# Two-layer hybrid decoder trunk: a new order of the first transfers, bank-by-bank turns with the last pair, and raw halves by layer and pair

### What does this kernel compute?

```python
def reference(x, positions, ...):
    ...
    for l in range(DEPTH):                       # DEPTH = 2
        h = rms_norm(x, norm_mix_pre[l])
        p = h @ w_in[l]                          # 2048 columns in, all heads' projections out
        dn_qkv, dn_z, dn_b, dn_a, p_pool, sq, sk, sv = jnp.split(p, IN_OFFSETS, axis=-1)
        y_dn = gated_deltanet(dn_qkv, dn_z, dn_b, dn_a, ...)
        y_pool = multiscale_pool(p_pool, pool_w[l], pool_scale[l])
        y_swa = swa_sink_attention(sq, sk, sv, swa_sinks[l], cos, sin)
        mix = jnp.concatenate([y_dn, y_pool, y_swa], axis=-1) @ w_out[l]
        x = x + rms_norm(mix, norm_mix_post[l])
        h = rms_norm(x, norm_ffn_pre[l])
        f = conv_glu_ffn(h, ffn_w_up[l], ffn_conv_w[l], ffn_conv_b[l], ffn_w_down[l])
        x = x + rms_norm(f, norm_ffn_post[l])
    return x
```

### Which lines change?

- At the beginning, x is loaded in halves of 1024 columns, and the first pair in four quarters between and behind them, each with a semaphore of its own. The gate weights, the second pair, most of the constants, the positions and 19 of the 24 tables follow on SyncE's queue. ScalarE issues only the identity and the five tables of layer 0's first norm, and starts on the quarters one by one. The angles, sines and the other parameters are worked on among the pairs of the head.
- The last pair of a sub-layer is multiplied bank by bank; the two first blocks of token tile 0 are turned ahead of those of tile 1; the order of the post-norm's steps on ScalarE and VectorE follows. In the down projection (and in the loaded halves it reads) the order of the quarters changes with it.
- A pair's raw half is chosen by layer and pair, (l + q) % 2, rather than by the pair alone; each pair's waits follow. Layer 1's gate weights get a semaphore of their own and are loaded at the start of layer 1's stream.

```diff
+        def slot(l, q):
+            return (l + q) % 2
...
+        def raw_part(l, q, s):
+            n = s % 2 * 2 + s // 2 if q >= P_DOWN else s
+            return raw[:, slot(l, q), n * 1024:(n + 1) * 1024]
...
         @blk.sync
         def _(sp):
-            for t in range(TT):
-                sp.dma_start(x[:, t, :], a["x"][0, t * P:(t + 1) * P, :]).then_inc(sem(f"x_in{t}"), 16)
+            x_half(0)
+            first_pair(0)
+            first_pair(1)
+            x_half(1)
+            first_pair(2)
+            first_pair(3)
             def pair(l, q, j, dst, src):
-                sp.wait_ge(lo_done, l * SUBS + 8 * j + (4 * q + 4))
-                sp.dma_start(dst, src).then_inc(landed[q % 2], 16)
+                sp.wait_ge(lo_done, l * SUBS + 8 * j + (4 * q if q < 3 else 4 * q + 4))
+                sp.dma_start(dst, src).then_inc(landed[slot(l, q)], 16)
...
                 sp.wait_ge(sem("mixed"), l + 1)
+                if l == 0:
+                    sp.dma_start(gw[:, 0:KT * NBA].rearrange("p (k n) -> p k n", n=NBA),
+                                 w_in[0, :, :, COL_BA:COL_BA + NBA]).then_inc(sem("first_gw"), 16)
+                    form_a(l, 2, 0, w_in, HEAD[1][0])
+                    sp.dma_start(const[:, P:C_ALL], a["consts"][:, P:C_ALL]).then_inc(sem("const_in"), 16)
+                    sp.dma_start(scr[:, 0, 0:T].bitcast(I32),
+                                 a["positions"].broadcast_to([P, T])).then_inc(sem("pos_in"), 16)
+                    for d, v in param_loads(1)[0] + param_loads(0)[1] + param_loads(1)[1]:
+                        sp.dma_start(d, v).then_inc(sem("params_in"), 16)
...
 # ScalarE
-            act.dma_start(const[:], a["consts"]).then_inc(sem("const_in"), 16)
...
-                for dst, src in loads:
-                    act.dma_start(dst, src).then_inc(sem("params_in"), 16)
+            act.dma_start(const[:, 0:P], a["consts"][:, 0:P]).then_inc(sem("ident_in"), 16)
+            for d, v in param_loads(0)[0]:
+                act.dma_start(d, v).then_inc(sem("first_par"), 16)
...
+                    for s in range(3):
+                        act.wait_ge(sem(f"first_in{s}"), 16)
+                        act.activation(w_hi[:, s, :], raw[:, 1, s * 1024:(s + 1) * 1024], ACT.Copy).then_inc(hi_done, 1)
+                        if s == 0:
+                            act.wait_ge(sem("par_ready"), 1)
+                            pre_norm(l, 0, R_PRE, (0,))
+                        if s == 1:
+                            pre_norm(l, 0, R_PRE, (1,))
...
                 for c in range(4):
                     square(0, c)
+                square(1, 0)
+                square(1, 1)
                 hi_next(0)
+                square(1, 2)
+                square(1, 3)
                 hi_next(1)
-                for c in range(4):
-                    square(1, c)
...
 # VectorE, norm_out
                 post_mean(l, f, 0)
-                lo_next(0)
+                weigh(l, f, 1, 0)
                 update(l, f, 0, 0)
+                weigh(l, f, 1, 1)
                 update(l, f, 0, 1)
-                for c in range(3):
-                    weigh(l, f, 1, c)
+                weigh(l, f, 1, 2)
+                update(l, f, 0, 2)
                 post_mean(l, f, 1)
                 weigh(l, f, 1, 3)
-                update(l, f, 0, 2)
                 dve.drain()
-                for c in range(3):
-                    update(l, f, 1, c)
+                update(l, f, 1, 0)
+                update(l, f, 1, 1)
+                lo_next(0)
...
 # VectorE, norm_in
-                    if b in (2, 3):
-                        late(b - 2, 3)
+                    if b == 1:
+                        late(1, 2)
+                    if b == 2:
+                        late(0, 3)
+                    if b == 3:
+                        late(1, 3)
...
 # TensorE
+            def turn_two(l, f):
+                for t in range(TT):
+                    for c in range(2):
+                        turn_half(l, f, c, t)
             def first_in(l):
-                turn(l, 0, 0)
-                turn(l, 0, 1)
+                turn_two(l, 0)
...
             def pair_b_last(l, q, j, m, f):
...
-                    for s in range(4):
+                    for c in range(4):
+                        for k in range(2):
+                            s, at_c = 2 * (c // 2) + k, slice(512 * (c % 2), 512 * (c % 2 + 1))
...
-            pe.wait_ge(sem("const_in"), 16)
-            pe.wait_ge(sem("params_in"), DEPTH * 16 * N_PARAM_DMAS)
+            pe.wait_ge(sem("ident_in"), 16)
+            pe.wait_ge(sem("first_par"), 16 * N_FIRST)
...
+            def late_turn():
+                pe.wait_ge(sem("params_in"), LATE_PARAMS)
...
                     if q == 2:
                         gate_turn(l)
+                        if l == 0:
+                            late_turn()
```

More of the change, by code:

```diff
@@ L735, in delta_pe, with param_loads @@
             turn(7, o_m).then_inc(sem("o_turned"), 1)
+        def param_loads(l):
+            dnc = a["dn_conv_w"].rearrange("l k (r c) -> l (k r) c", c=P)
+            fc = a["ffn_conv_w"].rearrange("l k (r c) -> l (k r) c", c=P)
+            fb = a["ffn_conv_b"].rearrange("l (r c) -> l r c", c=P)
+            first = [(rows1[r:r + n, l, :], v[l]) for r, n, v in (
+                (R_PRE, KT, a["norm_mix_pre"].rearrange("l (r c) -> l r c", c=P)),
+                (R_FFN, KT, a["norm_ffn_pre"].rearrange("l (r c) -> l r c", c=P)),
+                (R_DNC, DN_TAPS * DN_TILES, dnc),
+                (R_PS, NPOOL, a["pool_scale"].rearrange("l (r c) -> l r c", c=P)),
+                (R_DNW, 1, a["dn_norm_w"].rearrange("l (r c) -> l r c", c=P)))]
+            rest = [(rows2[p0:p0 + r1 - r0, l, b, :], src[l, r0:r1, :])
+                    for src, r0, r1, b, p0 in ((fc, 0, 128, 0, 0), (fc, 128, 256, 1, 0),
+                                               (fc, 256, 264, 2, 0), (fb, 0, 88, 2, 8))]
+            rest += [(heads_all[:, l, i, :], a[name][at(l), :].broadcast_to([P, DN_H]))
+                     for i, name in enumerate(("dn_a_log", "dn_dt_bias", "swa_sinks"))]
+            return first, rest
@@ L751, in form_a @@
                      w[at(l), :, :, bass.ds(col, 256)].rearrange("l p k n -> (l p) k n"))
             def form_b(l, q, j, w, k):
-                pair(l, q, j, raw_b[:, q % 2, :, :],
+                pair(l, q, j, raw_b[:, slot(l, q), :, :],
                      w[at(l), :, bass.ds(k, 2), :].rearrange("l p k n -> (l p) k n"))
@@ L881, in gate_hi, with pre_norm @@
             def gate_hi(l):
-                act.wait_ge(landed[0], landed_by(l, 0))
+                act.wait_ge(sem("gates_in"), 16 * l)
                 act.activation(gw_hi[:], gw[:], ACT.Copy).then_inc(hi_done, 4)
[L885 to L890, removed]
+            def pre_norm(l, f, col, blocks=range(8)):
+                later = {1: (0, 0), 2: (0, 1), 3: (0, 2), 4: (0, 3), 5: (1, 0), 6: (1, 1)}
+                for b in blocks:
                     act.wait_ge(sem("h_turned"), 16 * l + (8 * f + b + 1))
@@ L897, in pre_norm @@
                         x_squares(l, f, *later[b])
+                if 7 in blocks:
+                    x_squares(l, f, 1, 2)
+                    x_squares(l, f, 1, 3)
             def post_norm(l, f, hi_next):
@@ L974, in _ @@
+                    act.wait_ge(landed[1], 16)
+                    act.activation(w_hi[:, 3, :], raw[:, 1, 3072:4096], ACT.Copy).then_inc(hi_done, 1)
+                    pre_norm(l, 0, R_PRE, range(2, 8))
+                    act.wait_ge(sem("first_gw"), 16)
+                    act.activation(gw_hi[:], gw[:], ACT.Copy).then_inc(sem("first_gw_hi"), 1)
+                else:
+                    pre_norm(l, 0, R_PRE)
                 for q in range(2, P_GROUP + 1):
@@ L979, in _ @@
                                        ACT.Copy).then_inc(sem("gate_half"), 1)
+                    if l == 0 and q == 3:
+                        act.wait_ge(sem("angle_ready"), 1)
+                        act.activation(sin_t[:], scr[:, 1, 0:T], ACT.Sin).then_inc(sem("sined"), 1)
+                        act.activation(cos_t[:], scr[:, 1, 0:T], ACT.Sin, scale=0.5).then_inc(sem("sined"), 1)
                     if q == 4:
@@ L1090, in lo_part @@
                 dve.wait_ge(hi_done, l * SUBS + 8 * j + (4 * q + s + 1))
-                dve.tensor_tensor(w_lo[:, s, :], raw[:, q % 2, s * 1024:(s + 1) * 1024],
+                dve.tensor_tensor(w_lo[:, s, :], raw_part(l, q, s),
                                   w_hi[:, s, :].bitcast(F32), ALU.subtract).then_inc(lo_done, 1)
@@ L1182, in between @@
                     norm_out(l, 1, lambda s: None)
-                    for t in range(TT):
-                        late(t, 3)
+                    update(l, 1, 0, 3)
+                    update(l, 1, 1, 2)
+                    update(l, 1, 1, 3)
             def x_lo(l, q, j, k, f, m):
@@ L1207, in _ @@
             dve.memset(small[:], 0.0)
```

(141 more changed lines are left out.)

55 lines of the change are left out of this document (31 added, 24 removed).

### What did one profiled run look like?

One profiled execution on the slowest core, in us unless ns is written; L12 is line 12 of the kernel. 1 busy time (PEld: TensorE's weight loads), 2 busy tenths in 40 slices (PEclk: granted clock), 3 DMA queues, 4 the chain that ended last, 5 costly groups with the idle time before them and its releaser, 6 DMA issues.

```text
span 2398.3 us, 37246 instructions
## 1 busy us (share of the span) xinstructions
PE 2326.5 (97%) x14040; PEld 2060.9 (86%) x14040; DVE 1632.0 (68%) x2305; ACT 1081.9 (45%) x1405; POOL 45.2 (2%) x55
## 2 busy tenths in 40 slices
PE   5999999999999999999989999999999999999998
PEld 5999987788888888888889999877888888888886
DVE  4676665677778778554567766656877877785455
ACT  3454443544444444444445544346444444444443
POOL 0000001000000000000000000100000000000000
PEclk9999999999999999999999999999999999999999
DMA  6443334465655656555455333345565565565553
GB/s 200 151 131 114 104 99 141 163 205 176 199 184 184 200 176 211 192 189 196 162 160 163 119 106 106 101 157 181 176 199 185 183 200 176 193 210 180 205 181 134
DMA packets 294311, 401.28 MB, mean 167 GB/s; under 512 B 9160, under 2 KB 269282, under 8 KB 282210
## 3 DMA queue, kind: packets, MB, share of 16 engines
q1 hardware_dynamic: 291968, 399.20, 50.4%
q10 hardware_dynamic: 2274, 1.12, 0.2%
HBM read 398.20 MB, written 2.10 MB: 167 GB/s over the span
## 4 chain that ended last, share of the span: by engine, by line
PE 90%; DVE 5%; DVEq 2%; DMA 1%; ACT 1%; issue 1%; SPq 0%; ACTq 0%
PE ps L1436 27%; PE ps L1417 14%; PE ps L1419 14%; PE ps L1418 14%; PE ps L1442 13%; PE ps L650 4%; DVE w_lo L1091 1%; DMA raw<-in_w_in 1%; PE ps L655 1%; PE ps L1484 1%; PE ps L708 1%; ACT w_hi L872 1%; PE ps L722 1%; DVEq L1294 0%; DVE scratch L1126 0%
## 5 line engine op out<-in xcount | busy, mean ns | idle before, releaser
L872 ACT ACTIVATE w_hi<-raw 128x1024 fp32r<-128x1024 f32 x744 | 786.2, 1061 | 1032.8 <-PE ps L1442 527.8
L1091 DVE TENSOR_TENSOR w_lo<-raw,w_hi 128x1024 fp32r<-128x1024 f32 x744 | 895.5, 1223 | 478.5 <-ACT w_hi L872 471.9
L1436 PE MATMUL ps<-h_both,w_hi 128*128 128x512 f32 x2816 | 888.0, 396 | 2.1 <-DVE w_lo L1091 2.1
L1442 PEld LDWEIGHTS ps<-h_both,w_lo 128*128 128x128 f32 x2816 | 530.2, 188 | 124.7
L1442 PE MATMUL ps<-h_both,w_lo 128*128 128x256 f32 x2816 | 554.9, 278 | 0.0
L1436 PEld LDWEIGHTS ps<-h_both,w_hi 128*128 128x128 f32 x2816 | 430.3, 189 | 3.8 <-DVE w_lo L1091 2.5
L1417 PE MATMUL ps<-w_hi,h_both 128*128 128x512 f32 x960 | 375.6, 391 | 3.4 <-DVE w_lo L1091 1.3
L1419 PE MATMUL ps<-w_hi,h_both 128*128 128x512 f32 x960 | 373.7, 389 | 0.0
L1418 PE MATMUL ps<-w_lo,h_both 128*128 128x512 f32 x960 | 373.6, 389 | 0.0
L1417 PE MATMUL ps<-h_both,w_hi 128*128 128x256 f32 x1216 | 354.2, 291 | 4.9 <-DVE h_both L1113 2.8
L1418 PE MATMUL ps<-h_both,w_hi 128*128 128x256 f32 x1216 | 345.9, 284 | 0.0
(11 more groups left out here) (193 smaller groups left out, 1253.2 us busy)
## 6 DMA issues: line engine op xcount, KB each, us to landing
raw<-in_ffn_w_up SPq DMA_DIRECT2D x88, 2048.0 KB, 8.0
raw<-in_ffn_w_down SPq DMA_DIRECT2D x44, 2048.0 KB, 7.7
raw<-in_w_in SPq DMA_DIRECT2D x38, 2048.0 KB, 8.2
raw<-in_w_out SPq DMA_DIRECT2D x64, 512.0 KB, 6.1
x<-in_x SPq DMA_DIRECT2D x2, 1024.0 KB, 8.4
scratch<-in_norm_mix_post SPq DMA_DIRECT2D x2, 1024.0 KB, 9.5
scratch<-in_norm_ffn_post SPq DMA_DIRECT2D x2, 1024.0 KB, 9.9
out_x<-x SPq DMA_DIRECT2D x4, 512.0 KB, 3.1
```

The lines of the kernel that those rows point to most:

```text
L872: act.activation(w_hi[:, s, :], raw[:, q % 2, s * 1024:(s + 1) * 1024], ACT.Copy).then_inc(hi_done, 1)
L1091: dve.tensor_tensor(w_lo[:, s, :], raw[:, q % 2, s * 1024:(s + 1) * 1024], w_hi[:, s, :].bitcast(F32), ALU.subtract).then_inc(lo_done, 1)
L1436: pe.matmul(ps[:, up_bank(q - P_UP, i), :], w_hi[:, s, c:c + P], h_both[:, k, :, :].rearrange("p a n -> p (a n)"), start=k == 0, stop=Fals ...
L1442: return pe.matmul(ps[:, up_bank(q - P_UP, i), 0:T], w_lo[:, s, c:c + P], h_hi[:, k, :], start=False, stop=True, skip_group_check=True)
```

### What were the times without the change?

| what | value |
|---|---|
| median of 3 runs | 2396.8 us (2394.18 to 2397.29) |
| the profiled execution's own time | 2400.11 us |
| its span | 2398.3 us |
| TensorE matmuls (PE) busy | 2326.5 us, 97% |
| VectorE (DVE) busy | 1632.0 us, 68% |
| ScalarE (ACT) busy | 1081.9 us, 45% |
| mean granted TensorE clock | 0.993 of full speed |
| moved by DMA | 401.28 MB, mean 167 GB/s |
| one 2 MB pair of w_in, issue to landing (median) | 8.2 us |

### What did the forecast say?

TensorE, busy for 97% of the span, was taken to carry the kernel, so time returns only where it idles: 15 (beginning) + 3.6 (joints) + 2.4 (tail) = 21 us off, giving 2376 us, range 2366 to 2385.

### Faster or slower?

The edit saved 1.0% of the run time.

The kernel after takes 2370.84 us (median of 4 runs, 2368.67 to 2372.75) against 2396.66 us before: a ratio of 0.9895, 95% interval 0.9882 to 0.9907, or 25.8 us less. The forecast was 2376 us.

What follows compares the result with a forecast made beforehand.

Steps and rivals of the forecast that it cites:

- 15 us from the beginning: Up to the spread: with fewer loads needed first, the first matmul moves from 30.92 to about 16 us, about 15 us off.
- 3.6 us from the three joints between sub-layers: At the three joints: bank by bank order leaves a single square, mean and root behind the last matmul; 3.6 us in all.
- 2.4 us from the tail: At the tail on VectorE: three weighings and one update move ahead, about 2.4 us.
- 1.2 us of waiting from each joint: At each joint: about 1.2 us less of the turns' waits, which total 14.7 us in four waits before.
- the halves are worth nothing: At the layer joint: handing the raw halves out by layer loads a pair earlier, counted as nothing.
- the start of the first matmul: At the beginning: needing half of x, a quarter of a pair and five tables, it comes at about 16 us.
- The landing of the first five tables: At the beginning: put at 12 to 14 us, after the positions, a small early transfer that arrived at 11.83 us.
- 2 us were counted: At the beginning, between the five tables' landing and the first matmul: 2 us for the parameter copy and the two splits.
- the 21.6 us up to the spread: From first matmul to spread: stays about as long, as x's second half and the last quarter arrive in time.
- that split in its sum: At the joints on VectorE: one split of the weights and one more update then stand ahead of the matmuls.
- The feared loss: In the head: 19 late tables take 20 us again, starve the third and fourth pair, giving 2402 us; chance of slower 0.03.

### Why the time fell inside the range, and which terms of the sum were off

The forecast was 2376 us as 15 us from the beginning, 3.6 us from the three joints between sub-layers and 2.4 us from the tail, with nothing counted for handing out the raw buffer's halves by layer. The measured gain is 25.8 us, 5 us more than the sum. The main cause is the beginning, as forecast: with the new beginning alone the kernel took 2381.33 us against 2396.5, 15.2 us less. Two steps were wrong: that the new order takes 1.2 us of waiting from each joint (at two of the three it took 0.2), and that the halves are worth nothing.

- **The beginning was forecast as 15 us; the trace shows 18.3.** The spread behind the gate moved from 52.55 to 34.23 us. Two terms behind the start of the first matmul, put at 16 us, were off in opposite directions. The landing of the first five tables was put at 12 to 14 us, from the positions, which had landed at 11.83 us; they landed at 8.68 us. From there to the first matmul 2 us were counted, and it took 4.65 us (13.33 us), because sixteen turns of x, 3.62 us, stand in between. That the 21.6 us up to the spread would stay about as long held (20.9 us), partly by luck: the first 24 matmuls took 3.07 instead of 5.26 us, and a new gap of 1.63 us behind them took most of that back. Some of the 18.3 us went again: the end of layer 0's output projection came 17.6 us earlier.
- **What gates the beginning was named rightly, and can be split.** With x and the first pair in parts but all 24 tables awaited, the parameter turns started at 20.99 us and the kernel took 2384.07 us, 13 more than with the whole change. With the tables late but x and the first pair whole, it took 2378.03 us, 7 more. Putting the tables out of the way counts most. Where all 24 were awaited, ScalarE was issuing them, the constants and the positions until 14.91 us of the 20.99.
- **The 1.2 us at each joint were mis-sized, and what the first and the third gave was mostly the clock.** The joints shrank by 2.3, 4.4 and 1.0 us. At the first and the third, TensorE's idle time hardly moved (3.5 to 3.3 us): the wait for x became shorter, 3.5 to 1.8 us, but behind the turns stands a new wait of 1.5 us for the split activations, which VectorE makes behind a split of weights that was moved there. The forecast had that split in its sum, but left 1.2 us over. The rest of the 2.3 and 1.0 us is the granted clock. At the first joint before, it fell to 0.50 (1.2 GHz) during the wait, stood there for some 7 us and at 0.76 on average, and after it stayed at 1.00 (2.4 GHz); at the third it rose from 0.77 to 0.88 on average. The new order does not ensure that: in the kernels profiled, eleven joints have its two waits of 1.8 and 1.5 us, and this first one is the only one at 1.00; the others took 13.5 to 15.0 us. With the waits filled by turns that do nothing useful, all three joints took 12.2 to 12.3 us at a clock of 1.00 in the one execution that was profiled: what is left of them beyond that is clock, not waiting.
- **That the halves are worth nothing was wrong.** The forecast took the layer joint for one like the others, though the kernel before had ScalarE wait 5.28 us there for layer 1's first pair, which had to go into the half that layer 0's last pair still held. With the whole change TensorE's idle time there fell from 7.8 to 3.3 us. With only the halves by layer and pair added to the new beginning, that joint fell from 17.9 to 13.8 us, TensorE's waits in it by 4.0 us, and the kernel took 2375.68 us. With the raw half again chosen by the pair alone, and all else as after, TensorE waited 1.3 us more there, and the kernel took 2374.01 us, 3.3 us more than the whole change. So the bank order and the halves remove in part the same wait, and the halves are worth 4.0 us without the bank order and 1.3 us with it; the whole times vary too much to tell.
- **The tail, forecast as 2.4 us, gave 1.0** (10.9 to 9.95 us from the last matmul to the end). Weighings did move ahead of the last matmul, but from that matmul to the first update behind the last root it still takes 1.8 us (1.7 before). Five updates follow there on VectorE, 3.40 us, and before the six that followed took 4.24; the forecast counted the moved work as if it had all been on the chain.
- **The feared loss did not come.** The 19 late tables in the weights' queue were to starve the third and fourth pair. The third pair did come late enough for ScalarE to wait 3.43 us (to 38.23 us), but TensorE was busy without a gap from 34.5 to 101 us: the pairs were far enough ahead.

That several terms were off in both directions and the time still fell inside the range of 2366 to 2385 us is partly luck: the waits at the joints gave less than forecast at two and more at one, and the clock at the first joint and the layer joint's halves made up for that and for the tail. Nearly 3 us of the 29.1 us between the two traces lie in the long stretches between the joints, 1.5 of them between the second joint and the third (422.3 against 420.8 us). There the granted clock of the kernel before fell at 1518 to 1528 us (0.89 and 0.76 in the two halves of these 10 us), and that of the kernel after did not; in two other kernels with the new beginning, one with x and the first pair loaded whole and one with the raw half chosen by the pair alone, it fell there too (0.88 and 0.78, 0.86 and 0.79). So these 1.5 us are the clock's and not the change's doing; the rest of the 3 us stays open.

The Trainium skill's page "DMA: Bandwidth & Descriptors", section "Issuing engines are not separate DMA queues", says that transfers started by different engines end up on the same 16 DMA engines and interleave. This case agrees: with all 24 tables issued early by ScalarE, SyncE's loads of the first pair's quarters took 12.0 us (median) from issue to landing, and 8.9 us with five.

### What carries over to other kernels?

At a kernel's beginning, list for the first matmul what it needs byte by byte, and issue that and nothing else ahead of it; tables for later go behind the second weight load, where a busy TensorE hides them. Count the small loads too: issuing 24 of them, the constants and the positions kept ScalarE until 14.91 us here. Where a buffer is handed out by a counter's parity, look at the seams between loops: an odd count puts two neighbours into the same half, and a load that is early everywhere else is late there. (Of the 94 pairs of a layer here, the first is the gate weights and uses no half; 93 pass through the two halves.) When a short wait at a seam is worked on, read the clock column beside the idle time, and in more than one trace: breaking the wait up with eight turns kept the clock up at one joint of eleven, filling it with turns kept it up at all three of the one execution profiled.

### What did the runs show of the hardware?

- Two joints with the very same waits on TensorE (1.82 and 1.47 us with eight turns between) took 12.2 us in one execution and 15.0 in another; the granted clock behind them was 1.00 in one and 0.50 in the other. So such a joint's length is not a constant of the program; eleven joints with these waits took 12.2 to 15.0 us. The Trainium skill's page "TensorE: Matmul & The Clock Gate", section "What's actually happening", says that the array's clock follows how busy the array has lately been; the profiled execution with filled waits agrees, at 1.00 in all three joints.
- At the beginning, the first 24 matmuls took 5.26 us behind idle gaps of 2.79 us (the kernel before) and 5.69 us (x and the first pair loaded whole), and 3.07 us behind one of 0.83 us (the kernel after). The profile's clock column reads 1.00 in all these stretches, so there only the matmuls' pace shows the difference, not the column.
